# Sample caches: 26 background DRAM-to-DRAM conversions, queries built early, strided values cast straight to SBUF

**Profiler page.** The page is one execution under the profiler, slowest core; times in us unless marked ns, Lnnn a source line. Parts: engine busy times, 40 slices in busy tenths (PEclk is TensorE's granted clock), DMA queues, the critical chain, the costliest instruction groups (busy, mean ns, idle before and its releaser), DMA issues. The chain is left out here.

```text
span 1432.4 us, 24974 instructions; the slowest of 8 cores (1417.8 to 1432.4 us)
## 1 busy us (share of the span) xinstructions
PE 1129.7 (79%) x7386; PEld 573.5 (40%) x7386; DVE 683.3 (48%) x1373; ACT 585.4 (41%) x1178; POOL 455.6 (32%) x696
## 2 busy tenths in 40 slices
PE   3789988888727722296969696299999999999997
PEld 2457644444314321043424243244444444444443
DVE  0446657777732200024343435156666666626565
ACT  1457536666623310025252525245555555511111
POOL 2424445555563522125252525312222121000000
PEclk9999999999858755597989897699999999999999
DMA  9985643333269997972020201247575534023331
GB/s 145 162 141 143 160 128 65 64 64 66 63 82 122 142 145 96 211 116 103 15 104 16 81 15 45 49 45 88 61 87 63 58 33 42 30 85 118 118 118 59
DMA packets 187028, 127.14 MB, mean 89 GB/s; under 512 B 107878, under 2 KB 168530, under 8 KB 186834
## 3 DMA queue, kind: packets, MB, share of 16 engines
q0 software_dynamic: 111120, 64.70, 34.1%
q1 hardware_dynamic: 75778, 60.85, 16.3%
HBM read 141.09 MB, written 28.10 MB: 118 GB/s over the span
## 5 line engine op out<-in xcount | busy, mean ns | idle before, releaser
L1525 PE MATMUL psum<-arena 128*128 128x512 bf16 (+1 forms) x1760 | 316.9, 344 | 0.0
L1525 PEld LDWEIGHTS psum<-arena 128*128 128x128 bf16 x1760 | 148.7, 98 | 168.1 <-issue 3.3
L569 PE MATMUL psum<-arena 128*128 128x512 bf16 (+3 forms) x952 | 209.3, 357 | 5.6 <-ACT arena L667 4.8
L1542 PE MATMUL psum<-arena 128*128 128x512 bf16 (+1 forms) x748 | 165.0, 384 | 4.3 <-DVE arena L1622 3.3
L1634 DVE SCALAR_TENSOR_TENSOR arena<-arena 128x512 f32<-128x512 f32 x88 | 66.2, 752 | 128.0 <-ACT arena L1597 120.3
L569 PEld LDWEIGHTS psum<-arena 128*128 128x128 bf16 (+1 forms) x952 | 94.8, 117 | 73.9 <-issue 23.9
L1348 DVE TENSOR_TENSOR arena<-psum,arena 128x512 f32<-128x512 f32 (+1 forms) x80 | 44.4, 594 | 165.7 <-PE psum L1268 152.8
L661 ACT ACTIVATE arena<-psum,arena 128x256 bf16<-128x256 f32 (+1 forms) x320 | 116.6, 458 | 5.7 <-DVE arena L788 5.7
L1542 PEld LDWEIGHTS psum<-arena 128*128 128x128 bf16 (+1 forms) x748 | 74.2, 99 | 94.1 <-issue 9.0
L788 DVE TENSOR_REDUCE arena<-psum 128x2 f32<-128x512 f32 (+1 forms) x160 | 90.4, 607 | 39.4 <-PE psum L619 39.0
L1589 ACT COPY arena<-psum 128x512 f32<-128x512 f32 x88 | 51.6, 587 | 124.4 <-PE psum L1525 98.3
(11 more groups left out here) (194 smaller groups left out, 1573.6 us busy)
## 6 DMA issues: line engine op xcount, KB each, us to landing
arena<-cb POOLq DMA_DIRECT2D x64, 256.0 KB, 13.2
arena<-wup POOLq DMA_DIRECT2D x44, 256.0 KB, 5.8
arena<-xp SPq DMA_DIRECT2D x16, 512.0 KB, 3.8
h_scr<-arena POOLq DMA_DIRECT2D x16, 512.0 KB, 3.0
arena<-h_scr SPq DMA_DIRECT2D x16, 512.0 KB, 4.3
y_p<-arena SPq DMA_DIRECT2D x16, 512.0 KB, 2.9
arena<-wdn POOLq DMA_DIRECT2D x11, 512.0 KB, 8.9
cb_p<-arena SPq DMA_DIRECT2D x21, 256.0 KB, 2.6
```

Of the source, the lines that this page charges most:

```text
L569: ins = pe.matmul(bank(pc["i"] % 2, pc["n"], 0, 0, pc["ntok"]), pc["x"](kc), pc["W"][:, kc, pc["c0"]:pc["c0"] + pc["n"]], start=(kc == 0), ...
L1525: ins = pe.matmul(bank(2 * (c % 4) + part, TT_), wu[j % 3][:, kc, part * 128:(part + 1) * 128], hTv[:, kc, t0:t0 + TT_], start=(kc == 0), ...
L1542: ins = pe.matmul(bank(b0 + hf, 512, 0, 0, n), gT[:, j, s0:s0 + n], Wd[:, j, hf * 512:(hf + 1) * 512], start=(j == 0), stop=(j == NJ - 1))
```

**Old kernel.**

| what | before |
|---|---|
| time, median of 3 (lowest to highest) | 1436.42 us (1434.07 to 1437.15) |
| profiled execution's own time / span of its slowest core | 1433.91 / 1432.4 us |
| busy: TensorE, VectorE, ScalarE, GpSimd | 79%, 48%, 41%, 32% |
| first and last key transpose of the sample stage (line 940) | start at 419.0 and 495.0 us |
| products with the values (lines 1034, 1039) | from 512.4 us; the last sequence's begin at 565.7 us |
| first matmul of the merge stage (line 1260) | 592.2 us |
| one issue of a value load on GpSimd (line 905) | 0.757 us mean, 7.1 to 49.1 us to landing |

**Reference program.**

```
_sample_mixer(x, cache_a, caches_b, ...):       # 16 sequences of 4 new tokens a core
    qa, ka, va, qb, kb, vb = project(x); rotate qa, ka, qb, kb
    A:  k_all = [cache_a k (128 rows), ka];  p = sink_softmax(mask(q . k_all * SCALE))
        oa = p . [cache_a v, va]
    B:  for (win, dil) in ((128,1), (512,4), (2048,16)):   # caches cb1, cb2, cb3
            rows i, i-dil, i-2*dil, ... of the cache (f32 in DRAM) and the new rows
            s = q . k[idx] * SCALE;  p, lse = softmax(s);  out = p . v[idx]
        ob = combination of the three groups by softmax(lse)
```

**Modification.** The 24 key loads behind the first eight of `cb2`, and the small values (`ca`, `cb1`), are cast DRAM to DRAM by 26 DMAs that GpSimd issues during the prompt stage; the sample stage loads the bf16 copies on SyncE's queue, in a key ring of 16. Keys of `ca` and `cb1`, the first eight keys of `cb2`, and the queries are brought to SBUF and built during the prompt stage, in the place of buffers that are free by then. The 32 value loads stay on GpSimd, from the f32 caches, with a ring of 10 pairs. `n_cast` is 16, so no strided value is converted in DRAM.

```diff
+    K.kv_scr = {nm: [nc.dram_tensor("%s_%s" % (nm, w), [NS, 128, 4, 256], BF16).ap() for w in ("k", "v")] for nm in ("cb2", "cb3")}
+    K.v_a = nc.dram_tensor("ca_v", [NS, 128, 128], BF16).ap()
+    K.v_0 = nc.dram_tensor("cb1_v", [NS, 128, 256], BF16).ap()
+    K.n_cast = 16
 ...
 # proj_attn, GpSimd
+            casts = [("cb2", n, 0) for n in range(8, NS)] + [("cb3", n, 0) for n in range(NS)] + [(nm, n, 1) for n in range(K.n_cast, NS) for nm in ("cb2", "cb3")]
+            NCAST = len(casts) + 2
+            def cast_next(x):
+                if x < 2:
+                    src, dst = (I["ca"][:, :, 128:256], K.v_a) if x == 0 else (I["cb1"][:, :, 256:512], K.v_0)
+                    pool.dma_start(out=dst, in_=src).then_inc(d_kv, 16)
+                    return
+                nm, n, v = casts[x - 2]
+                pool.dma_start(out=K.kv_scr[nm][v][n], in_=I[nm][n].rearrange("(m r) c -> m r c", r=4 if nm == "cb2" else 16)[:, 0:4, 256 * v:256 * v + 256]).then_inc(d_kv, 16)
+            def prepare(x):
+                if x == 0:
+                    pool.wait_ge(p_pj, max(pc["i"] for pc in pieces if pc.get("W") is wD) + 1)
+                    pool.wait_ge(p_pv, 32)
+                    pool.wait_ge(p_s, 64)
+                    pool.dma_start(out=K.KA[:, :, :], in_=I["ca"].rearrange("n m c -> m n c")[:, :, 0:128]).then_inc(d_pre, 16)
+                elif x == 1:
+                    pool.dma_start(out=K.K0[:, :, :], in_=I["cb1"].rearrange("n m c -> m n c")[:, :, 0:256]).then_inc(d_pre, 16)
+                elif x < 10:
+                    pool.dma_start(out=K.Kd[x - 2][:, :, :], in_=I["cb2"][x - 2].rearrange("(m r) c -> m r c", r=4)[:, 0:4, 0:256]).then_inc(d_pre, 16)
+                elif x < 15:
+                    pool.memset(K.Qsp[:, 2 * (x - 10):2 * (x - 10) + 2, :, :], 0.0).then_inc(o_qz, 1)
 ...
+                elif x < 26:    # two masked copies into Qd a step (tensor_tensor with halves)
 ...
+                elif x < 36:    # one copy of Qd into the spread Qsp a step
 ...
             for s in range(NSTEP):
+                if 24 <= s <= STEP_N:
+                    cast_next(s - 24)
+                elif s > STEP_N + 10 and s - 34 < NCAST:
+                    cast_next(s - 34)
+                if s >= STEP_N + 1:
+                    prepare(s - STEP_N - 1)
 ...
 # attn_sample, SyncE
+            def load_k(i):
+                if i >= KR:
+                    sp.wait_ge(p_sc, U_0 + i - KR + 1)
+                sp.dma_start(out=Kd[i % KR][:, :, :], in_=K.kv_scr["cb2" if i < NS else "cb3"][0][i % NS]).then_inc(d_kd[i % KR], 16)
+            for i in range(8, 24):
+                load_k(i)
+            sp.dma_start(out=VA[:, :, :], in_=K.v_a.rearrange("n m c -> m n c")).then_inc(d_va, 16)
+            sp.dma_start(out=V0[:, :, :], in_=K.v_0.rearrange("n m c -> m n c")).then_inc(d_v0, 16)
 ...
 # attn_sample, GpSimd: behind smb only the values are left (VR = 10, KR = 16)
-            for n in range(NS):
+            for n in range(K.n_cast):
                 if n >= VR:
                     pool.wait_ge(p_pv, n - VR + 1)
                 for gi, (src, r_) in enumerate(((I["cb2"], 4), (I["cb3"], 16))):
-                    pool.dma_start(out=Vd[n % VR][:, gi, :, :], in_=src[n].rearrange("(m r) c -> m r c", r=r_)[:, 0:4, 256:512]).then_inc(d_vd[n % VR], 16)
+                    pool.dma_start(out=Vd[n % VR][:, gi, :, :], in_=src[n].rearrange("(m r) c -> m r c", r=r_)[:, 0:4, 256:512]).then_inc(d_vw[n % VR], 16)
```

More of the change, by code:

```diff
@@ L86, in _consts @@
     return dict(ident=np.eye(128, dtype=np.float32), maskr=np.ascontiguousarray(maskr),
-                smb=np.ascontiguousarray(smb), rope=_rope_tables())
+                smb=np.ascontiguousarray(smb), rope=_rope_tables(), halves=np.kron(np.eye(2), np.ones((64, 1))).astype(np.float32))
 def _prep_weights(w_in, w_br_a, conv_w, conv_b, ln):
@@ L111 @@
     ("convw", [128, NJ, 3]), ("convb", [128, NJ]), ("ln", [4, D]), ("lncol", [128, 4, 8]), ("sinkb", [1, 8]),
-    ("ident", [128, 128]), ("maskr", [128, 3, 128]), ("smb", [128, 768]), ("sinkr", [128, 4]), ("rope", [128, 49, 2, 96]),
+    ("ident", [128, 128]), ("maskr", [128, 3, 128]), ("smb", [128, 768]), ("sinkr", [128, 4]), ("rope", [128, 49, 2, 96]), ("halves", [128, 2]),
 ]
@@ L133, in build @@
     K.g_scr = [nc.dram_tensor("g_scr%d" % g, [SEQ, 264], F32).ap() for g in range(2)]
+    K.kv_scr = {nm: [nc.dram_tensor("%s_%s" % (nm, w), [NS, 128, 4, 256], BF16).ap() for w in ("k", "v")] for nm in ("cb2", "cb3")}
+    K.v_a = nc.dram_tensor("ca_v", [NS, 128, 128], BF16).ap()
+    K.v_0 = nc.dram_tensor("cb1_v", [NS, 128, 256], BF16).ap()
+    K.n_cast = 16
+    K.qch = [0, 1, 2, 3, 4, 5, 9, 10, 13, 14]
     with ExitStack() as st:
@@ L175, in proj_attn @@
     wD = A.alloc([8, 1536], BF16)
+    QKD = A.alloc([4, ND, 128], BF16)
+    VD = A.alloc([ND, 260], BF16)
+    end_d = A.off
     wN = A.alloc([8, 1536], BF16)
@@ L178, in proj_attn @@
     ropeS = A.alloc([1, 192], F32)
-    QKD = A.alloc([4, ND, 128], BF16)
-    VD = A.alloc([ND, 260], BF16)
     VN = A.alloc([4, 390], BF16)
@@ L201, in proj_attn @@
     sinkb = A.alloc([1, 8], F32)
+    halves = A.alloc([1, 2], F32)
     nsinkb = A.alloc([1, 8], F32)
@@ L210, in proj_attn @@
     assert A.off <= K.OFF_P, A.off
+    A.at(8 * NT * 2)
+    K.Qsp = A.alloc([10, NS, 32], BF16)
+    K.Qd = A.alloc([10, 128], BF16)
+    K.KA = A.alloc([NS, 128], BF16)
+    K.K0 = A.alloc([NS, 256], BF16)
+    K.Kd = [A.alloc([4, 256], BF16) for _ in range(8)]
+    assert A.off <= end_d
     STEP_S2, STEP_S1, STEP_N = 32, 34, 37
@@ L348, in proj_attn @@
     NU_ = len(slots_out)
+    d_hv, d_kv, d_pre, o_qz, o_qd = K.sem("d_hv_p"), K.sem("d_kv_p"), K.sem("d_pre_p"), K.sem("o_qz_p"), K.sem("o_qd_p")
     d_c, d_id = K.sem("d_c_p"), K.sem("d_id_p")
@@ L395, in proj_attn @@
     rope_row = lambda c: 4 * c if c < 8 else 4 * c + 1
+    n_sample_r = sum(1 for pc in roped if pc["ti"] < 0 or pc["step"] < STEP_S2)
     last_roped = {}
@@ L406, in _ @@
                 sp.dma_start(out=ropeD[c][:, :, :], in_=rope_in[:, rope_row(c):rope_row(c) + 4, :]).then_inc(d_rope[c], 16)
+            sp.dma_start(out=halves[:, 0, :], in_=I["halves"][:, :]).then_inc(d_hv, 16)
             sp.dma_start(out=sinkb[:, 0, :], in_=I["sinkb"][0:1, :].partition_broadcast(128)).then_inc(d_snk, 16)
@@ L461, in _ @@
             sp.wait_ge(d_c, 32)
+            sp.wait_ge(d_kv, 16 * (2 + 8 + NS + 2 * (NS - K.n_cast)))
+            sp.wait_ge(d_pre, 160)
             for q in range(3):
@@ new lines, in prepare @@
+            def prepare(x):
[10 more added lines that the diff above has]
+                    pool.memset(K.Qsp[:, 2 * (x - 10):2 * (x - 10) + 2, :, :], 0.0).then_inc(o_qz, 1)
+                elif x == 15:
+                    pool.wait_ge(d_hv, 16)
+                elif x < 26:
+                    pc_ = x - 16
+                    if x == 16:
+                        pool.wait_ge(o_qz, 5)
+                        for q in range(4):
+                            pool.wait_ge(d_q[q], 16 * ((n_sample_r + 3 - q) // 4))
+                    for j in range(2):
+                        pool.tensor_tensor(out=K.Qd[:, pc_, :].rearrange("p (g k j t) -> p g k j t", k=4, j=2, t=4)[:, :, :, j, :],
+                                           in0=QS[:, K.qch[pc_], :].rearrange("p (k g t) -> p g k t", g=4, t=4),
+                                           in1=halves[:, 0, j:j + 1].unsqueeze(2).unsqueeze(3).to_broadcast([128, 4, 4, 4]), op=MUL).then_inc(o_qd, 1)
+                elif x < 36:
+                    pc_ = x - 26
+                    if x == 26:
+                        pool.wait_ge(o_qd, 20)
+                    base = K.Qsp[:, pc_, 0:4, 0:8]
+                    spread = bass.AP(tensor=base.tensor, offset=base.offset, ap=[base.ap[0], [32, 4], [136, 4], [1, 8]])
+                    pool.tensor_copy(out=spread, in_=K.Qd[:, pc_, :].rearrange("p (g k x) -> p g k x", k=4, x=8)).then_inc(o_qd, 1)
@@ L809, in attn_sample @@
     idb, QS, VS, oaT, obT = K.idb, K.QS, K.VS, K.oaT, K.obT
-    A.at(8 * NT * 2)
-    KA = A.alloc([NS, 128], BF16)
-    K0 = A.alloc([NS, 256], BF16)
+    KR, VR = 16, 10
+    KA, K0, Qsp, Qd = K.KA, K.K0, K.Qsp, K.Qd
+    A.at(8 * NT * 2 + 25088 + 8 * 2048)
+    Kd = K.Kd + [A.alloc([4, 256], BF16) for _ in range(KR - 8)]
     VA = A.alloc([NS, 128], BF16)
     V0 = A.alloc([NS, 256], BF16)
-    KR, VR = 8, 8
-    Kd = [A.alloc([4, 256], BF16) for _ in range(KR)]
     Vd = [A.alloc([2, 4, 256], BF16) for _ in range(VR)]
-    Qsp = A.alloc([10, NS, 32], BF16)
-    Qd = A.alloc([10, 128], BF16)
     Sb = A.alloc([2, 1344], F32)
@@ L848, in attn_sample @@
     d_bank = {("g1", 0): 0, ("g1", 1): 1, ("g2", 0): 5, ("g2", 1): 2}
-    def spread(pc):
-        base = Qsp[:, pc, 0:4, 0:8]
-        return bass.AP(tensor=base.tensor, offset=base.offset, ap=[base.ap[0], [32, 4], [136, 4], [1, 8]])
     d_m, d_skr = K.sem("d_m"), K.sem("d_skr")
```

(29 more changed lines are left out.)

**Outcome.** The edit saved 0.68% of the run time.

The changed kernel took 1425.89 and 1426.67 us in its two undisturbed executions, 1424.4 us of span in the profiled one, against 1436.4 us before: a ratio of 0.9932, 95% interval 0.9908 to 0.9956, or 10 us faster.

A forecast was written before the change was run, and what follows sets the result against it. The prediction took GpSimd's cast queue to bound the sample stage: 55 us gained there, perhaps 4 taken back by SyncE's key loads, about 8 lost in the prompt stage. 1436 - 51 + 8 = 1393 us, range 1378 to 1415.

The forecast's parts named there:

- What bounds the sample stage: Sample stage: GpSimd's cast queue was said to bind it, with TensorE waiting 82.4 us in all.
- The gain ahead of the scores: Sample stage: waits of 37.8 us ahead of the scores should go but for some 3 us, gaining 35 us.
- the three waits before and between the scores: Sample stage: TensorE's waits for first keys 14.7 us, later keys 14.6 us and queries 8.5 us, 37.8 us in all.
- the sum: Whole kernel: 1436 us, less 51 for the sample stage, plus 8 for the prompt stage, gives 1393 us.
- The 3 us that the forecast left for the mask: Sample stage, ahead of the scores: some 3 us of waiting for the mask would remain of 37.8 us.
- The price in the prompt stage: Prompt stage: casts and GpSimd's some 40 us of added work fit in gaps; delayed rotation adds cost about 8 us.
- the forecast's way to slower: Prompt stage: GpSimd's in-order program delays some 36 rotation steps by 1.5 us, transposes land late; 60 us lost, 1445 us; slower 0.05.

**Why the forecast had the direction right and the size wrong.**

The main cause of the outcome: the background transfers were issued so densely in steps 24 to 45 of the prompt stage's 97, four of them as single transfers of 2,048 packets, that the 16 DMA engines did not carry them in time beside the prompt's own stores and transposes. The stretch went from 68.8 to 103.7 us, and the prompt stage gave back 37.6 of the 45.9 us that the sample stage and its borders had gained. With the background transfers cut to 8 of 128 rows and every issue kept, 33.6 us of the prompt's loss vanished; with the same bytes spread over steps 43 to 90, in pieces of 512 packets, 29.1 us vanished and the kernel took 1398 to 1404 us.

**What bounds the sample stage: right.** The forecast took GpSimd's cast queue as the bound. With its 32 key loads gone from there, the products with the values went from 54.7 to 25.9 us; the forecast had 28 us for them, from 12 loads at 2.3 us behind the ring of ten. The other 20 took 74 us from the first issue to the last landing, not 46, but were still in before the products began (525.5 and 534.7 us on the slowest core).

**The gain ahead of the scores: over-sized.** The forecast had 35 us for the three waits before and between the scores; 15.2 us came (14.4 to 5.3 us at the entry, 75.6 to 69.5 us through the key transposes). The values gave 28.8 us where the sum took 20. Net the stage gave 45.9 us against 51, a miss of 5, but only because 20 us too much here and 9 too little there partly cancelled, which is luck. The 3 us that the forecast left for the mask stand in no row; the mask's wait was 4.9 us. Most of the missing part is a new wait for keys of 15.5 us that the forecast did not see. In the changed kernel SyncE's queue (columns: start, us, queue, line, operation, count) did this:

```profile
477.50 0.44 SPq L937 DMA_DIRECT2D arena<-ca_v  x1
478.15 13.36 SPq L938 DMA_DIRECT2D arena<-cb_v  x1
491.62 16.56 SPq L933 DMA_DIRECT2D arena<-cb_k  x8
```

The key loads by themselves (shortest, median and longest issue in ns, first and last start):

```profile
L933 SPq DMA_DIRECT2D arena<-cb_k x24: 319/406/13232, 450.7 to 507.8; - x24
```

And TensorE did this:

```profile
494.20 0.60 PE L1022 MATMUL psum<-arena 128*32 128x512 bf16 x2
510.33 1.01 PE L993 MATMUL psum<-idb,arena 128*128 128x128 bf16 x8 [15.53 <-DMA arena<-cb_k]
```

The last eight key loads stand in the program behind the load of the `cb1` values, whose issue held the queue for 13.4 us. The issue of the first of them began at 491.6 us and was held for 13.2 us itself, to 504.9; its tile landed at 510.1, and TensorE stood from 494.8 to 510.3 us. Two issues in a row of 9 to 15 us each stand at this place on every core, here and in the later runs that load these values in the same way. That the order of these loads is the cause is read from the traces and was not tried, and why the second issue is held is not known.

**The price in the prompt stage: the step that failed.** The forecast put 60 us of casts into DMA engines "that are a third busy", said that these and GpSimd's added work "fit in the gaps", and priced the whole at 8 us, from delays of the adds that GpSimd does for the rotation of queries and keys. It cost 37.6 us. Three things were wrong in it.
- The amount. The cast queue did 77.5 + 36.8 = 114 us of work there, not 60. The keys loaded straight to SBUF were left out, and the four transfers of `ca` and `cb1` have four times the packets of a cast (16 x 128 against 128 x 4).
- The place. A share of a third is the mean from 230 us on. The first 14 casts are issued from 156 us on, where each step also stores 256 KB of prompt cache and the share was already 0.61 (160 to 190 us in the kernel before), and the ten loads follow directly. Steps 24 to 45 needed 113 us of engine work and lasted 69. Most of the loss sits at the large transfers: steps 25 to 28, with two of them, lost 11.4 us, steps 34 to 41, with the next two behind four casts, 9.1, and steps 41 to 45, with the eight key loads that follow, 6.2, while steps 30 to 33, with one cast of 512 packets each, lost 1.9. The 12 casts that fell into steps 48 to 59 cost 3.5 us at most: there the forecast's picture held.
- The carrier. GpSimd's added program, priced as the main source of delay, costs at most some 4.2 us: that is all that remained when the transfers were cut to 8 of 128 rows. What the trace shows in its place is the prompt's transposes and stores landing late: 6.7 us for a store of prompt cache instead of 2.6. The adds were held up, but by these stores (24.8 us of waits between 150 and 270 us).

Part of the loss goes with TensorE's clock. Where it stood waiting, in steps 24 to 45, its mean granted clock went from 0.97 to 0.83, between the full 2.4 GHz and the half, and it was busy 71.7 us instead of 63.3; with the transfers cut to 8 rows both were back (0.96 and 63.8). The forecast had no term for it.

The Trainium skill says under DMA: Bandwidth & Descriptors, section "Issuing engines are not separate DMA queues", that DMAs started by the scalar, sync or gpsimd engine "will ultimately run on the same 16 DMA engines and interleave with each other". This trace agrees: with the casts issued by GpSimd the landing of SyncE's transposes went from 2.4 to 6.8 us, and with the casts cut to 8 rows it was 2.7.

Late transposes behind the casts, one half of the forecast's way to slower, were part of the mechanism that acted; that way was priced at 60 us together with steps held up by GpSimd's program and was given one chance in twenty. A deeper ring for the staged stores, from three tiles to five, left the time where it was (ratio to the kernel before 0.9941 against 0.9932, and 5.5 us less in the prompt stage): the waits moved from the stores to the transposes.

What stays open: whether spreading the transfers or cutting the large ones brought the 29.1 us, as both changed together, though with all of them moved late and the large ones whole 21.8 us of loss remained, 17.0 of it in the steps of the large ones; whether the DMA engines themselves or the memory behind them set the limit; and the 8.7 us of the prompt's loss with the transfers spread evenly. Up to 4.2 of these may be GpSimd's program; the rest was not taken apart.

**What to carry to other kernels.**

Moving transfers into the background of another stage is a sum of its own: add the packet time that they bring to the packet time that is there, stretch by stretch, and compare with the stretch's length, not with the stage's mean share. Here a stretch was asked for more than it had (113 us of 69), its own small transfers landed late and the stage grew, whichever buffer showed the wait; the same bytes, one piece of 512 packets a step, cost a quarter (8.7 against 37.8 us). Take the stretch as short as a step: with everything moved late, 57 us asked of 69 still cost 11.1, as the background fell into the last few steps, two transfers of 2,048 packets among it. And leave room, as the stage's own packets took 48.5 us of the engines beside the casts where they had taken 35.7. A deeper ring at the place where the wait showed gave 5.5 us of 37.8: the same engines stood behind it.

**What was not expected of the hardware.**

- A packet of the cast queue cost about the same with the background's mix of DRAM-to-DRAM casts and loads as with loads to SBUF alone: 67.3% of 120 us on 16 engines over 18,329 packets (445 B on average) is 70 ns each, against 72 ns in the kernel before (0.795 x 270 us x 16 / 47,704, 350 to 620 us).
- One load of 128 x 16 pieces of 512 B on SyncE's queue, beside value loads on the cast queue, kept its issue busy for 13.4 us and landed after 30.9 us. The key load of 256 KB behind it was held in its issue for 13.2 us, where the key loads were issued in 0.4 us and landed after 9.9 us (medians).
- With the late key loads and the small values all reading one copy of 256 KB in DRAM, the wait for the key tile grew from 15.5 to 33.4 us. Whether the shared copy or the repeated small pieces did that was not tried.
